# Samples' retention in (head, token) rows, and key quads moved between projection tiles

**Profile.** One profiled execution on the slowest core, in us unless ns is written; L12 is line 12 of the kernel. 1 busy time (PEld: TensorE's weight loads), 2 busy tenths in 40 slices (PEclk: granted clock), 3 DMA queues, 4 the chain that ended last, 5 costly groups with the idle time before them and its releaser, 6 DMA issues.

```text
span 1398.0 us, 27176 instructions
## 1 busy us (share of the span) xinstructions
PE 1337.6 (96%) x10402; PEld 1204.9 (86%) x10402; DVE 579.8 (41%) x1134; ACT 447.9 (32%) x704; POOL 185.3 (13%) x250
## 2 busy tenths in 40 slices
PE   6999999999998999999999899998999999999994
PEld 6999999999997778888766665577999999999994
DVE  3323333222246229977540544437433333322236
ACT  3333333321134323333141413335422222222234
POOL 0000000023432201122640030003200000000020
PEclk9999999999999999999999979999999999999997
DMA  4222222223323346678756757410232222222321
GB/s 178 90 76 90 85 80 90 83 76 116 110 84 97 118 132 236 227 257 303 262 174 212 253 199 232 145 34 28 76 90 89 80 86 90 90 72 83 94 83 65
DMA packets 69466, 176.94 MB, mean 127 GB/s; under 512 B 9681, under 2 KB 13778, under 8 KB 69138
## 3 DMA queue, kind: packets, MB, share of 16 engines
q1 hardware_dynamic: 59090, 148.09, 33.4%
q0 software_dynamic: 9440, 24.18, 5.0%
q10 hardware_dynamic: 864, 3.73, 0.7%
HBM read 168.93 MB, written 7.02 MB: 126 GB/s over the span
## 4 chain that ended last, share of the span: by engine, by line
PE 91%; DVE 3%; DMA 2%; ACT 2%; issue 1%; POOL 0%; SPq 0%; POOLq 0%; ACTq 0%; DVEq 0%
PE ps L411 89%; PE ps L414 2%; DMA dring<-in_k_pool 2%; DVE scr L1439 1%; ACT xbuf L995 1%; DMA wring<-in_wu 1%; DVE rbuf L1432 0%; ACT x_high L995 0%; DVE big L1432 0%; ACT scr L995 0%; DVE rbuf L1444 0%; DVE big L1444 0%; ACT lg L995 0%; DVE w_low L1333 0%; ACT w_high L995 0%
## 5 line engine op out<-in xcount | busy, mean ns | idle before, releaser
L411 PE MATMUL ps<-x_high,w_high 128*128 128x280 f32 (+1 forms) x1408 | 412.0, 293 | 20.3 <-DVE x_low L1339 9.5
L411 PE MATMUL ps<-x_high,w_low 128*128 128x280 f32 (+1 forms) x1408 | 410.5, 292 | 0.0
L411 PE MATMUL ps<-x_low,w_high 128*128 128x280 f32 (+1 forms) x1408 | 410.2, 291 | 0.0
L1333 DVE TENSOR_TENSOR w_low<-wring,w_high 128x1024 fp32r<-128x1024 f32 (+1 forms) x136 | 168.3, 1240 | 492.8 <-ACT w_high L995 492.7
L411 PEld LDWEIGHTS ps<-x_high,w_high 128*128 128x128 f32 x1408 | 267.4, 190 | 22.1 <-issue 18.7
L995 ACT ACTIVATE w_high<-wring 128x1024 fp32r<-128x1024 f32 (+1 forms) x136 | 140.3, 1033 | 446.8 <-PE ps L411 431.7
L411 PEld LDWEIGHTS ps<-x_low,w_high 128*128 128x128 f32 x1408 | 268.0, 190 | 0.0
L411 PEld LDWEIGHTS ps<-x_high,w_low 128*128 128x128 f32 x1408 | 267.5, 190 | 0.0
L411 PE MATMUL ps<-h_high,w_high 128*128 128x280 f32 (+1 forms) x704 | 204.5, 290 | 0.0
L411 PE MATMUL ps<-h_high,w_low 128*128 128x280 f32 (+1 forms) x704 | 203.8, 289 | 0.0
L411 PE MATMUL ps<-h_low,w_high 128*128 128x280 f32 (+1 forms) x704 | 203.6, 289 | 0.0
(11 more groups left out here) (231 smaller groups left out, 1620.1 us busy)
## 6 DMA issues: line engine op xcount, KB each, us to landing
dring<-in_v_pool SPq DMA_DIRECT2D x128, 256.0 KB, 3.6
wring<-in_wg SPq DMA_DIRECT2D x44, 512.0 KB, 3.6
wring<-in_wu SPq DMA_DIRECT2D x44, 512.0 KB, 3.6
wring<-in_w_in SPq DMA_DIRECT2D x33, 512.0 KB, 5.1
wring<-in_wd SPq DMA_DIRECT2D x32, 512.0 KB, 3.6
dring<-in_k_pool POOLq DMA_DIRECT2D x64, 256.0 KB, 4.2
dring<-in_k_pool SPq DMA_DIRECT2D x64, 256.0 KB, 3.1
wring<-in_wd SPq DMA_DIRECT2D x16, 384.0 KB, 3.2
```

The costliest lines, as they stand in the source:

```text
L411: return nc.tensor.matmul(out, lhs, rhs, start=start, stop=stop, **kw)
L1333: v.tensor_tensor(out[:, to, 0:n], w4[:, s, 0:n], high[:, to, 0:n].bitcast(F32), ALU.subtract) \
```

**Timings so far.**

| what | value |
|---|---|
| time, median of 3 runs | 1396.32 us (1396.31 to 1397.5) |
| time of the profiled execution | 1399.71 us |
| span of the profiled execution | 1398.0 us |
| TensorE busy (matmul) | 1337.6 us, 96% |
| VectorE, ScalarE, GpSimd busy | 579.8, 447.9, 185.3 us |
| chain that ended last | 91% TensorE, 3% VectorE, 2% DMA, 2% ScalarE |
| 615 to 650 us: TensorE busy, DMA | 33.92 of 35.00 us, 294 GB/s |
| 803 to 830 us: TensorE busy, granted clock | 25.95 of 27.00 us, 0.75 |

**Computes.**

```python
def _retention_chunk(q, k, v, s_prev, lg):
    ...
    inner = jnp.einsum('bnhd,bmhd->bhnm', q, k) * decay[None]
    intra = jnp.einsum('bhnm,bmhe->bnhe', inner, v)
    xi = jnp.exp((n[:, None] + 1.0) * lg[None, :])
    sp = s_prev.astype(jnp.float32)
    cross = jnp.einsum('bnhd,bhde->bnhe', q, sp) * xi[None, :, :, None]
    zeta = jnp.exp((L - 1.0 - n)[:, None] * lg[None, :])
    s_new = jnp.exp(L * lg)[None, :, None, None] * sp + jnp.einsum('bmhd,bmhe->bhde', k * zeta[None, :, :, None], v)
    return intra + cross, s_new
```

**Patch.** Samples' retention: keys, queries and values of the 32 sample tokens are laid in 128 rows (head, token). One product and one transpose take the place of four each; the four heads' cross products write four groups of 32 rows of one bank; the updates of four states are computed at once, as four products of 32 rows and 512 columns over values masked by sequence; GpSimd ages the states ahead, so the decay in the queries' table is changed to match, and five states have other places and are loaded earlier. Key pages: the first eight tiles take 20 of the 32 quads (two after every fourth half), the last eight take 12 (none after every fourth half), written out instead of looped. VectorE makes the first key tile's weight remainder ahead of pairing the queries.

```diff
+        def quads_of(h):
+
+            first, more = (h + h // 4, 1 + (h % 4 == 3)) if h < 16 else (20 + (h - 16) - (h - 16) // 4, int(h % 4 < 3))
+            return range(first, first + more)
...
@@ SyncE: loads @@
             for n in range(16):
                 weight((FIRST + n + 2) % 4, w_in[FIRST + n + 2])
-                for quad in (2 * (n % 2), 2 * (n % 2) + 1):
-                    key_quads(sp, n // 8, n % 8 // 2, quad, vf if n else [None] * 8, (0, 1))
+                for h in (2 * n, 2 * n + 1):
+                    for quad in quads_of(h):
+                        key_quads(sp, quad // 16, quad % 16 // 4, quad % 4, vf if quad > 1 else [None] * 8, (0, 1))
...
-            for n in range(3, NPAGE + 2):
+            for n in range(3, NPAGE - 3):
                 value_quad(sp, n // NPAGE, n % NPAGE, vf)
-            sp.wait_ge(sem("so_full"), 1)
+            sp.wait_ge(sem("madd"), 8)
+            sp.wait_ge(sem("rope_done"), 5)
+            sp.wait_ge(sem("w_free2"), OUT_W[2])
             sp.wait_ge(sem("w_free3"), OUT_W[3])
             for b in range(3, NB):
                 sp.dma_start(st_ap(b), state[b]).then_inc(sem(f"st_in{b}"), 16)
-            for pg in range(2, NPAGE - HELD + 2):
-                value_quad(sp, 1, pg, vf)
-            for s in range(3):
+            for n in range(NPAGE - 3, 2 * NPAGE - HELD + 2):
+                value_quad(sp, n // NPAGE, n % NPAGE, vf)
+            for s in range(2):
                 weight(s, w_out[s])
             sp.wait_ge(sem("so_att"), 1)
             sp.wait_ge(sem("st_out"), 16 * NB)
-            weight(3, w_out[3])
+            for s in range(2, 4):
+                weight(s, w_out[s])
...
@@ TensorE: key pages @@
-                    if n % 2 == a == 0:
-                        pe.wait_ge(sem("lg_done"), lgd.up())
-                    key_pages(0, 2 * (n % 2) + a)
...
+                    for quad in quads_of(2 * n + a):
+                        if quad % 4 == 0:
+                            pe.wait_ge(sem("lg_done"), quad // 4 + 1)
+                        key_pages(quad // 16, quad % 4)
+            for n in range(8, 16):
+                tile_ready(FIRST + n)
+                for a in range(2):
+                    tile_half(FIRST + n, a)
+                    for quad in quads_of(2 * n + a):
...
@@ TensorE: sample states @@
-                    ret_in(SMP, NS)
+                    mm(ps[:, 0, 0:P], kc, z[:, RQ:RQ + 4, SMP:T]).then_inc(sem("inner_full"), 1)
+                    tr(ps[:, 1, 0:P], kc, 0, P).then_inc(sem("kt_full"), 1)
                     value_pages(2)
...
-            cross = (4, 5, 6, 2)
-            for hd in range(RH):
-                mm(ps[0:NS, cross[hd], 0:P], it_b[0:NS, hd * P:hd * P + NS], vrs[0:NS, hd * P:(hd + 1) * P], True, False)
-            for b in range(NB):
-                pe.wait_ge(sem("qxb_done"), b + 1)
-                pe.wait_ge(sem(f"st_in{b}"), 16)
+            mm(ps[:, 4, 0:P], it_b[:, 0:P], vrs, True, False)
+
+            def state_parts(half):
+
+                if half:
+                    pe.wait_ge(sem("st_new"), 4)
                 for hd in range(RH):
-                    last = mm(ps[0:NS, cross[hd], 0:P], qx_b[:, 128 * (b % 2) + hd * NS + 256:128 * (b % 2) + (hd + 1) * NS + 256],
+                    last = mm(ps[:, hd, :], kz_b[32 * hd:32 * hd + 32, 0:P], v_m[32 * hd:32 * hd + 32, 512 * half:512 * half + 512])
+                last.then_inc(sem("dst_full"), 1)
+
+            def batch_cross(b):
+
+                if b % 4 == 0:
+                    pe.wait_ge(sem("qxb_done"), b // 4 + 1)
+                pe.wait_ge(sem("st_aged"), b + 1)
+                for hd in range(RH):
+                    last = mm(ps[32 * hd:32 * hd + 32, 4, 0:P], qx_m[:, P * b + NS * hd:P * b + NS * (hd + 1)],
                               st_ap(b)[:, hd * P:(hd + 1) * P], False, b == NB - 1)
                 last.then_inc(sem("cross_full"), 1)
-                pe.wait_ge(sem("kzb_done"), b + 1)
-                if b >= 2:
-                    pe.wait_ge(sem("st_new"), b - 1)
-                for hd in range(RH):
-                    last = mm(ps[:, b % 2, hd * P:(hd + 1) * P],
-                              rn_b[0:NS, hd * P:(hd + 1) * P] if b % 2 else kb_b[0:NS, hd * P:(hd + 1) * P],
-                              vrs[0:NS, hd * P:(hd + 1) * P])
-                last.then_inc(sem("dst_full"), 1)
-                if done[0] < 2 * NPAGE - HELD:
+
+            pe.wait_ge(sem("kz_done"), 6)
+            pe.wait_ge(sem("packed"), 3)
+            state_parts(0)
+            for b in range(NB):
+                batch_cross(b)
+                if b == 3:
                     value_pages(1)
+            value_pages(1)
+            state_parts(1)
...
@@ VectorE @@
             for t in range(Q + 1, FIRST):
                 low_mid(t)
+            low_mid(FIRST)
             pair_queries()
-            low_mid(FIRST)
...
-            def batch_parts(b):
...
-            batch_parts(0)
-            for b in range(NB):
-                if b + 1 < NB:
-                    batch_parts(b + 1)
+            for half in range(2):
+                v.tensor_tensor(qx_m[:, 512 * half:512 * half + 512].rearrange("p (b h m) -> p b h m", b=4, h=RH),
+                                qs.unsqueeze(1).broadcast_to([P, 4, RH, NS]),
+                                blk[:, 4 * half:4 * half + 4, :].unsqueeze(2).broadcast_to([P, 4, RH, NS]), ALU.mult) \
+                    .then_inc(sem("qxb_done"), 1)
+
+            def state_sum(b):
+
                 dve.wait_ge(sem("cross_full"), b + 1)
-                o = st_ap(b)
-                dve.wait_ge(sem("st_aged"), b + 1)
-                dve.wait_ge(sem("dst_full"), b + 1)
-                v.tensor_tensor(o, o, ps[:, b % 2, :], ALU.add).then_inc(sem("st_new"), 1)
...
+                dve.wait_ge(sem("dst_full"), b // 4 + 1)
+                o = st_ap(b).rearrange("p (h m) -> p h m", h=RH)
+                v.tensor_tensor(o, o, ps[:, 0:4, P * (b % 4):P * (b % 4 + 1)], ALU.add).then_inc(sem("st_new"), 1)
+
+            for b in range(4):
+                state_sum(b)
+            dve.wait_ge(sem("cross_full"), NB)
+            group_stats(P, lambda hd: ps[:, 4, 0:P], 1)
+            state_sum(4)
+            offsets(4, P, 1)
+            for b in range(5, NB):
+                state_sum(b)
             gated(4, SMP, NS, 6)
...
@@ GpSimd @@
+            pool.wait_ge(sem("rope_done"), 8)
+            pool.tensor_copy(kc.rearrange("p (h m) -> p h m", h=RH), z[:, RK:RK + 4, SMP:T]).then_inc(sem("packed"), 1)
+            pool.wait_ge(sem("z_done"), RV + 4)
+            pool.tensor_copy(vc.rearrange("p (h m) -> p h m", h=RH), z[:, RV:RV + 4, SMP:T]).then_inc(sem("packed"), 1)
...
-            for b in range(NB):
-                pool.wait_ge(sem("cross_full"), b + 1)
+            def aged(b):
+
+                pool.wait_ge(sem(f"st_in{b}"), 16)
                 o = st_ap(b).rearrange("p (h m) -> p h m", h=RH)
                 pool.tensor_tensor(o, o, c("gam")[:, 8:12].unsqueeze(2).broadcast_to([P, RH, P]), ALU.mult) \
                     .then_inc(sem("st_aged"), 1)
+
+            for b in range(3):
+                aged(b)
+            pool.wait_ge(sem("tr_done"), 11)
+            pool.wait_ge(sem("rst_full"), 1)
+            pool.tensor_tensor(v_m.rearrange("p (b n) -> p b n", b=NB), vrs.unsqueeze(1).broadcast_to([P, NB, P]),
+                               c("blkcol").unsqueeze(2).broadcast_to([P, NB, P]), ALU.mult).then_inc(sem("packed"), 1)
+            for b in range(3, NB):
+                aged(b)
```

More of the change, by code:

```diff
@@ L60 @@
                ("maskg", 64), ("blkrow", 256), ("decs", 128), ("xis", 128), ("own", 32), ("tri4", 4), ("spread", 256),
-               ("zeta", 4), ("zetat", 4), ("zetas", 4), ("gam", 12), ("blkcol", 8), ("hsel", 8), ("ln", 48), ("eps", 1)):
+               ("zeta", 4), ("zetat", 4), ("zetas", 1), ("gam", 12), ("blkcol", 8), ("hsel", 8), ("ln", 48), ("eps", 1)):
     CONSTS[_n] = (_at, _w)
@@ L225, in build @@
         pt_b = [b.rearrange("p (h n) -> p h n", h=2) for b in (lg2[:, 0, 640:1920], scr[:, 0:1280])]
-        kb_b = scr[:, 2048:2560]
+        qx_m, v_m = scr[:, 2048:3072], scr[:, 3072:4096]
         dec, xi, sr = (aux[:, 516 + 512 * j:516 + 512 * (j + 1)] for j in range(3))
@@ L229, in build @@
         vr = rbuf[:, 0:2048].rearrange("p (t n) -> p t n", t=4)
-        vrs, vrt = (scr[:, 2560 + 512 * j:2560 + 512 * (j + 1)] for j in range(2))
+        vc, kc = scr[:, 3584:3712], scr[:, 4224:4352]
+        vrs, vrt = scr[:, 4096:4224], scr[:, 3072:3584]
         nmx, ssum = (small[:, 136 + 4 * j:140 + 4 * j].rearrange("p (s h) -> p s h", s=2) for j in range(2))
@@ L258, in value_group @@
                 return src, real(i), P, (vt if src == V else vr)[:, i, :]
-            return (src, SMP, NS, vrs[0:NS, :]) if i == 4 else (src, 0, META, vrt[0:META, :])
+            return (src, SMP, P, vrs) if i == 4 else (src, 0, META, vrt[0:META, :])
         def st_ap(b):
```

(122 more changed lines are left out.)

**Estimate beforehand.** TensorE was taken to bound the kernel, busy for 96% of the span. Savings of 5.5 us (projection tiles), 11 us (samples' retention) and 1 us (packed products) sum to 17.5 us, so 1379 us, range 1371 to 1388.

**Effect.** The edit hardly moved the run time (+0.36%).

The changed kernel took 1403.56 us (median of 10 runs, 1398.71 to 1408.81); the kernel before, measured beside it, 1400.32 us (10 runs). The ratio worked out from the runs is 1.0036 (95% interval 1.002 to 1.0052; the quotient of the two medians is 1.0023): slower by some 0.2 to 0.4%, where 1.2% less was forecast.

The account below looks back on a forecast made before the run.

Parts of the forecast that it names:

- The gap ahead of the first key tile: Projection tiles: TensorE's 3.3 us standstill before the first key tile should close with the weight remainder made first.
- The key quads: Key pages: 2.7 us of waits in the last eight tiles; four moved quads cost the same matmuls in the first eight.
- The samples' retention on TensorE: Intra products to first scores: 26.7 us falls to about 15.5, with cross products and updates overlapping in column and row groups.
- The 1 us more for the packed sample products: Ahead of the samples' retention, packing the sample products was to save 1 us beyond the 11 us.
- What lies behind it: End of samples' retention: VectorE adds four states, 0.69 us each; the last frees the scores; 11 us saved.
- GpSimd: Samples' retention: GpSimd's ageing of the states leaves the sequence altogether; no size of its own given.
- The route to a slower time: First tiles' 20 quads each wait 1.1 us while update groups run serially: 1402 us; chance of slower 0.03.
- the serial update groups: Samples' retention: if row groups don't overlap, each update group costs up to 8.3 us at slow clock; time near 1390.

**Why the prediction was wrong.**

The stretches of the profiled executions, worked out from the starts of the first key tile, the first late tile, the samples' intra product and the first output weight product (us):

| stretch | before | changed | one quad per half | output weights ahead | tables ahead | all three |
|---|---|---|---|---|---|---|
| first key tile to first late tile | 163.6 | 172.1 | 162.4 | 175.0 | 171.6 | 165.0 |
| first late tile to intra product | 124.6 | 129.5 | 129.2 | 129.5 | 125.6 | 126.1 |
| intra product to first output weight product | 27.1 | 22.1 | 20.5 | 11.6 | 20.3 | 12.0 |

The columns behind "changed" are the changed kernel with one thing altered each: one key quad after every half again; the loads of the first two output weight tiles issued ahead of the last two quads of value pages; GpSimd's loads of tables and states issued ahead of its wait for the late value tile; and all three. Where the key order is the same, the first row still differs by up to 3.4 us (171.6 to 175.0), so smaller differences there mean nothing.

The change was slower, 1403.56 against 1400.32 us, because of three waits for data that it made itself: 10.2 us for the first output weight tile (none before), 8.9 us for key pages (2.7 before), and 2.5 us for value pages (none before). After some of them TensorE ran at half clock for a time (granted clock 0.50 from 836 to 842 us, behind the longest). Together they ate up what the samples' retention saved, 15.6 us, and the 3.3 us ahead of the first key tile. With the order of the loads put right and one key quad after every half, the samples' new retention and the early weight remainder took 1382.9 us.

- **The gap ahead of the first key tile** (3.3 us, from pairing the queries before making the weight remainder): right. It closed to nothing.
- **The key quads** (5.5 us saved in all, because the four moved quads would cost "the same matmuls in the first eight tiles"): this step failed. It counted the matmuls, not the time in which a buffer is refilled. A quad that follows another in one half had 5.6 us for a reload that took 7.4 us, so four quads in the first eight tiles and the one after the last doubled half waited, 1.1 to 2.3 us each, and the clock fell after two of them. In the last eight tiles, which the change was to relieve, only that one wait of 1.7 us was left of the 2.7 us before; the price stood in the first eight. With one quad per half put back alone, the kernel took 1394.64 us, 8.9 us less; the waits fell to 1.6 us. The moved quads were not worth having; that the early remainder was is read from the gap in the trace, not from a run of its own.
- **The samples' retention on TensorE** (26.7 us to about 15.5): right in kind and too careful in size; 11.1 us, a saving of 15.6 us and not 11. The first three states' cross products took 1.51 us together, the last three 0.83 us, where one had taken 1.06 us before at its fastest, and the second update group took 1.14 us: the column groups and the row groups do overlap. The 1 us more for the packed sample products ahead of it does not show: from the first late tile to the intra product passed 124.6 us before, and 125.6 and 126.1 us in the two runs in which the tables are loaded ahead. The Trainium skill says in "TensorEngine Tiling (Array Packing)", section "Key Properties", that tiles work independently of each other and can load and multiply in parallel. The trace agrees: four products of 32 rows and 512 columns in four row groups took 1.14 us, where four of 128 columns in one row group had taken 1.15 us before.
- **What lies behind it** (the last sum "frees the scores", and with them the sum of 11 us): this step failed too. It ended the account at the first scores, although the next product needs a weight tile. The tile's load stands in SyncE's program behind value quads that wait for TensorE's own last value pages and then take SyncE 9.6 us to issue. It was asked for 15.1 us after the intra product, as before (15.2 us), while the first scores came 15.6 us sooner; so the request now came 4.1 us after the first scores, and the tile landed 7.0 us later. Before the change, the slow stretch had covered this. With the two weight loads put ahead of the last value quads alone, the kernel took 1394.82 us, 8.7 us less, and the wait was gone.
- **GpSimd** was only counted as leaving the sequence; that its waits move loads was left out. Packing the values made it wait for a late tile, and the tables and states behind that wait were loaded 16.5 us later, at 728 instead of 711.6 us, into the reload of a value quad. (6.0 us of this is the late tiles' own later start.) With the loads put ahead of that wait alone, the kernel took 1400.87 us, 2.7 us less; that is hardly clear of the noise, but the stretch from the first late tile to the intra product took 125.6 us instead of 129.5.

The route to a slower time that the prediction named (each of 20 key quads waits 1.1 us, and the row groups don't overlap: 1402 us) was half of what happened. Key quads waited longer, but only at the doubled halves and behind the last, and the row groups did overlap. Its price was not added up rightly either: the quads' 22 us alone lead from 1379 to 1401 us, and the serial update groups, for which the prediction itself counts 11 us, would come on top. That the measured time lies near 1402 us is chance.

**What to carry to other kernels.**

When a stretch gets shorter, look at the first load needed behind it, and at what its issue waits for: a queue that obeys program order and holds a load whose buffer is freed late delays all that stands behind it. With two buffers, a schedule is right when every reload has its full time between two uses of the same buffer; an average rate that fits does not show that. A new wait on a queue that also issues loads moves those loads too.

**What the runs showed of the hardware.**

- Issue time on SyncE counts: in the changed kernel the eight page loads of the last two value quads, with the reads of the second quad's page numbers between them, took 9.6 us to issue (819.52 to 829.12 us), about 1.2 us a load; the reads and what lies between them held 4.1 us of it (821.83 to 825.93 us). The first output weight tile, issued behind them, took another 7.0 us to land. With the two weight loads issued ahead of them, the same eight loads took 8.9 us.
- A wait of about 2 us was at times followed by a stretch at half clock: after the key quad at 589.45 us the granted clock of 589 to 595 us was 0.72, a mean of its two levels, 1.2 and 2.4 GHz. After other waits of 1.8 and 2.3 us the clock of the next window stayed at 1.00. So waits of like length had two prices; what decides between them was not tested.
